# Token sums as two one-pass products of a high and a low part instead of one float32 product

**Trace summary.** The page is one execution under the profiler, slowest core; times in us unless marked ns, Lnnn a source line. Parts: engine busy times, 40 slices in busy tenths (PEclk is TensorE's granted clock), DMA queues, the critical chain, the costliest instruction groups (busy, mean ns, idle before and its releaser), DMA issues. The chain is left out here.

```text
span 1857.8 us, 33596 instructions
## 1 busy us (share of the span) xinstructions
PE 1845.5 (99%) x11685; PEld 1624.9 (87%) x11685; DVE 1185.5 (64%) x1925; ACT 993.7 (53%) x1610; POOL 667.5 (36%) x530
## 2 busy tenths in 40 slices
PE   9999999999999999999999999999999999999999
PEld 7999988887778899998889999888877789999887
DVE  6989821378754998941098998114787459999311
ACT  6444554575656544454474445546657564444642
POOL 2366611112511266631115666111216012666210
DMA  8433398888238633378874334988881485333885
GB/s 230 122 103 100 114 218 190 183 203 199 63 92 192 139 111 102 101 190 195 192 171 114 97 106 124 218 191 202 188 202 34 100 205 128 110 95 112 203 196 133
DMA packets 78087, 277.23 MB, mean 149 GB/s; under 512 B 8624, under 2 KB 10928, under 8 KB 77744
## 3 DMA queue, kind: packets, MB, share of 16 engines
q1 hardware_dynamic: 48960, 175.67, 30.4%
q0 software_dynamic: 28464, 98.05, 29.7%
q10 hardware_dynamic: 576, 2.36, 0.4%
HBM read 175.91 MB, written 2.10 MB: 96 GB/s over the span
## 5 line engine op out<-in xcount | busy, mean ns | idle before, releaser
L560 POOL DMA_DIRECT2D w_lo<-raw x179 | 153.9, 869 | 769.9 <-ACT w_lo L1258 730.8
L632 POOL TENSOR_TENSOR w_lo<-s_sum,w_hi 128x512 fp32r<-128x512 f32 x200 | 318.0, 1604 | 244.0 <-ACT w_hi L1306 244.0
L1257 ACT ACTIVATE w_hi<-raw 128x1024 fp32r<-128x1024 f32 x155 | 164.0, 1058 | 338.3 <-PE bank L688 322.9
L688 PE MATMUL bank<-t_hi,w_hi 128*128 128x256 f32 x1152 | 326.7, 284 | 2.1 <-DVE zf L1787 2.1
L688 PE MATMUL bank<-t_lo,w_hi 128*128 128x256 f32 x1152 | 326.0, 283 | 0.0
L688 PE MATMUL bank<-t_hi,w_lo 128*128 128x256 f32 x1152 | 325.9, 283 | 0.0
L688 PE MATMUL bank<-a_hi,w_hi 128*128 (+1 forms) x832 | 324.6, 390 | 0.0
L688 PE MATMUL bank<-a_lo,w_hi 128*128 (+1 forms) x832 | 323.8, 389 | 0.0
L1306 ACT ACTIVATE w_hi<-s_sum 128x512 fp32r<-128x512 f32 x216 | 127.7, 621 | 275.3 <-DVE s_sum L1769 269.4
L688 PE MATMUL bank<-a_lo,w_lo 128*128 (+1 forms) x704 | 273.9, 389 | 0.0
L1699 DVE TENSOR_TENSOR a_hi<-zf,a_lo (+1 forms) x88 | 64.0, 731 | 322.3 <-ACT a_lo L1366 322.2
(11 more groups left out here) (210 smaller groups left out, 3884.7 us busy)
## 6 DMA issues: line engine op xcount, KB each, us to landing
raw<-weights SPq DMA_DIRECT2D x326, 512.0 KB, 4.2
w_lo<-raw POOLq DMA_DIRECT2D x179, 512.0 KB, 6.2
x<-x_t SPq DMA_DIRECT2D x4, 512.0 KB, 7.1
t_lo<-t_sum POOLq DMA_DIRECT2D x4, 512.0 KB, 6.6
b_lo<-hn POOLq DMA_DIRECT2D x4, 512.0 KB, 7.3
mem<-mem_t ACTq DMA_DIRECT2D x2, 1024.0 KB, 7.1
out_t<-x SPq DMA_DIRECT2D x8, 256.0 KB, 2.1
const<-consts SPq DMA_DIRECT2D x1, 481.5 KB, 9.8
```

What stands on the lines that cost most here:

```text
L560: G.dma_start(w_lo[:, s], raw[:, s], accum_op=ALU.add).then_inc(w_ready[pos], 16)
L632: G.tensor_tensor(out=fast_weight(l, e, product, 0, True), in0=s_sum[i - 1][:, :], in1=fast_weight(l, e, product, 0, False).bitcast(f32), ...
L688: return nc.tensor.matmul(out_, lhsT, rhs, start=start, stop=stop, skip_group_check=True)
L1257: nc.scalar.activation(w_hi[:, s], raw[:, s], ACT.Copy).then_inc(w_hi_done, 1)
```

**Starting point.**

- time, median of 3 runs: 1859.97 us (1858.53 to 1861.17)
- profiled execution, its own time: 1859.6 us
- span in the profile: 1857.8 us
- granted TensorE clock: 1.0
- TensorE (PE) busy: 1845.5 us, 99% of the span
- VectorE (DVE) busy: 1185.5 us, 64%
- ScalarE (ACT) busy: 993.7 us, 53%
- GpSimd (POOL) busy: 667.5 us, 36%

**Computes.**

```python
def rms_norm(x, g):
    xf = x.astype(jnp.float32)
    y = xf * lax.rsqrt(jnp.mean(xf * xf, axis=-1, keepdims=True) + EPS)
    return (y * g.astype(jnp.float32)).astype(x.dtype)

for l in range(DEPTH):                                             # DEPTH = 2
    x = x + 0.5 * swiglu(rms_norm(x, ffn1_norm[l]), ...)           # feed-forward, d_ff 2816
    h = rms_norm(x, mix_norm[l])
    z = h @ w_in[l]                                                # sparse attention, pooling,
    ...                                                            # memory attention
    x = x + jnp.concatenate([y_attn, y_pool, y_mem], -1) @ w_out[l]
    x = x + 0.5 * swiglu(rms_norm(x, ffn2_norm[l]), ...)
```

**Modification.** The 128x512 tile of folded squares is split like the other operands: ScalarE copies it to a rounded fp32r tile (`round_sum`), VectorE subtracts that from the tile and leaves the rest in a second fp32r tile, and TensorE multiplies both with ones, one pass each, into the same bank. The matrix of ones is no longer part of the loaded constants; GpSimd sets it at the start, before the zeros that the first TensorE products wait for. `round_sum` stands in ScalarE's queue behind the squares and the first round-ahead of a stage: ahead of the round-ahead of the first slot (`round_ahead(l, base)`) in the feed-forward stages, behind that of the first slot and two DMA issues in the mixing stage.

```diff
+            G.memset(ones[:, :].bitcast(f32), 1.0).then_inc(zeros_ready, 1)
             G.memset(a_hi[:, 0:T].bitcast(f32), 0.0).then_inc(zeros_ready, 1)
...
             def token_sums(l, ph):
-                pe.wait_ge(consts_loaded, 16)
-                pe.wait_ge(ssq_ready, l * 3 + (ph + 1))
-                mm(bank[4][:, :], con(C_ONES, P),
-                   chunk(sq if ph == 1 else ffn_sq, 0)).then_inc(sum_done, 1)
+                pe.wait_ge(sum_hi_ready, l * 3 + (ph + 1))
+                mm(bank[4][:, :], ones[:, :], (mix_sum_hi if ph == 1 else ffn_sum_hi)[:, :], True, False)
+                pe.wait_ge(sum_lo_ready, l * 3 + (ph + 1))
+                mm(bank[4][:, :], ones[:, :], (mix_sum_lo if ph == 1 else ffn_sum_lo)[:, :], False, True)\
+                    .then_inc(sum_done, 1)
...
-                    last = mm(bank[2][:, i:i + 1], sq[:, i * P:(i + 1) * P], con(C_ONES, 1))
+                    last = mm(bank[2][:, i:i + 1], sq[:, i * P:(i + 1) * P], ones[:, 0:1].bitcast(f32))
...
-            pe.wait_ge(zeros_ready, 1)
+            pe.wait_ge(zeros_ready, 2)
             warm(WARM_FIRST)
...
+            def round_sum(l, ph):
+
+                act.wait_ge(ssq_ready, l * 3 + (ph + 1))
+                nc.scalar.activation((mix_sum_hi if ph == 1 else ffn_sum_hi)[:, :],
+                                     chunk(sq if ph == 1 else ffn_sq, 0),
+                                     ACT.Copy).then_inc(sum_hi_ready, 1)
...
             def ffn(l, e):
                 base, q = FFN_BASE[e], l * 2 + e
                 prepare(l, 2 * e, (G_FFN1, G_FFN2)[e], base - 1)
+                round_sum(l, 2 * e)
                 round_ahead(l, base)
                 root(l, 2 * e)
...
                 act.dma_start(wpool[:, :], pool_w[ds(l, 1), :, :].rearrange("a p n -> (a p) n"))\
                     .then_inc(pool_w_loaded, 16)
+                round_sum(l, 1)
                 round_ahead(l, MIX_BASE["iq"] + 1)
                 root(l, 1)
...
                 V.tensor_tensor(out=sums[:, 0:T], in0=sums[:, 0:T], in1=sums[:, T:2 * T],
                                 op=ALU.add).then_inc(ssq_ready, 1)
+                hi, lo = ((mix_sum_hi, mix_sum_lo) if ph == 1 else (ffn_sum_hi, ffn_sum_lo))
+                dve.wait_ge(sum_hi_ready, l * 3 + (ph + 1))
+                V.tensor_tensor(out=lo[:, :], in0=sums[:, 0:T], in1=hi[:, :].bitcast(f32),
+                                op=ALU.subtract).then_inc(sum_lo_ready, 1)
```

More of the change, by code:

```diff
@@ L90 @@
 C_ID = 0
-C_ONES = C_ID + P
-C_CAUSAL = C_ONES + P
+C_CAUSAL = C_ID + P
 C_SEL = C_CAUSAL + T
@@ L170, in build @@
     const = new("const", CONSTS)
+    ones = new("ones", P, f32r)
     par = new("par", LAYERS * PARAMS)
@@ L210, in build @@
     sq = place("sq", DC * T, a_lo_at + 14 * tile_b)
+    mix_sum_hi = place("mix_sum_hi", T, a_lo_at + 15 * tile_b, f32r)
+    mix_sum_lo = place("mix_sum_lo", T, a_lo_at + 16 * tile_b, f32r)
     zf = place("zf", FC * T, a_hi_at)
@@ L215, in build @@
     ffn_sq = hn
+    ffn_sum_hi = place("ffn_sum_hi", T, a_hi_at + 15 * tile_b, f32r)
+    ffn_sum_lo = place("ffn_sum_lo", T, a_hi_at + 16 * tile_b, f32r)
     t_sum = {name: place(f"{name}_sum", 4 * HALF, a_hi_at + (CLASSIC + 2 * j) * tile_b)
@@ L281, in build @@
     ssq_ready = sem("ssq_ready")
+    sum_hi_ready = sem("sum_hi_ready")
+    sum_lo_ready = sem("sum_lo_ready")
     sum_done = sem("sum_done")
@@ L2187, in _constants @@
     c[:, C_ID:C_ID + P] = np.eye(P)
-    c[:, C_ONES:C_ONES + P] = 1
     c[:, C_CAUSAL + T - P:C_CAUSAL + T] = np.where(p[None, :] <= p[:, None], 0, NEG)
```

**Predicted.** TensorE, busy 99% of the span, was taken as the bound. 2 x 1.1 + 3 x 0.3 - 0.4 = +2.7 us, about +3.2 with restarts, gave 1863.2 us, between 1860.8 and 1866.3.

**After the run.** The edit hardly moved the run time (+0.15%).

| | before | after |
|---|---|---|
| time, median of 22 runs | 1860.01 us | 1863.40 us |
| span in the profile | 1857.8 us | 1860.5 us |
| TensorE busy | 1845.5 us | 1845.8 us |
| VectorE busy | 1185.5 us | 1189.4 us |
| ScalarE busy | 993.7 us | 996.5 us |

The medians differ by 3.4 us, just short of 0.2%. The ratio of the runs, after to before, is 1.0015, with a 95% interval of 1.0009 to 1.0021, which is 1.7 to 3.9 us: a small slowdown, but clear of noise.

What follows compares the result with a forecast made beforehand.

Steps and rivals of the forecast that it cites:

- The saving per sum: At each of six token sums on TensorE: two one-pass products take about 0.46 us against 0.86, saving 0.40 us.
- The loss in a mixing stage: At the token sum of both mixing stages: low product ends near 371.7 us against 370.6, 1.1 us lost, twice.
- The step that blamed ScalarE's queue: Layer 0's mixing stage: folded tile done at 369.22 us, but ScalarE busy until 370.12, so rounding starts only then.
- The loss in a feed-forward stage: Three feed-forward stages: ScalarE idle, but rounding and subtraction end the sum at 944.8 us against 944.51, 0.3 us lost each.
- some tenths for restarts: TensorE restarting after a wait: adds some tenths of a us, taking the total from +2.7 to about +3.2 us.
- The sum: Whole kernel: two mixing losses, three feed-forward losses and the first stage's gain give +2.7 us, about +3.2 with restarts.
- The way to a larger slowdown: Feed-forward stages: waiting rounding delays next round-ahead and root about 1.4 us; reaching TensorE in three stages would give 1867.4 us.

**Why the prediction was right.**

**The main cause.** The kernel is slower, by 3.4 us in the medians, because TensorE, 99% busy, now waits in its queue for a rounding on ScalarE and a subtraction on VectorE that did not stand before the sum of squares earlier. The two one-pass products are cheaper than the float32 one, but in five of six stages the wait costs more than they save (in layer 0's mixing stage TensorE stands idle for 0.80 us before the first of them and for 0.23 us before the second). Product by product, the two traces put the loss at 1.12 and 1.14 us in the two mixing stages and at 0.37 to 0.41 in three feed-forward stages, against 0.41 won in the first stage: +3.0 us in all. With the same two products put 2 us later in TensorE's queue in those five stages, and everything else left as it is, no sum waited and the kernel took 1857.64 us, less than the 1860 before. With the split still made and TensorE on the float32 product, it took 1860.58.

**The saving per sum** was forecast as 0.40 us (0.86 us of float32 product less 0.46 for two one-pass products). Measured where nothing waits: 0.41, in the first stage and in all six with the products moved. (The pace of 0.23 us for one product, on which the forecast rests, can be read in the trace of before: products behind the sum start at 370.82, 371.05 and 371.29.) The Trainium skill, page "FP8 and Floating Point Precision", section "TensorE Precision Notes", says that a true float32 product makes four passes through the array. The trace agrees: 0.86 us against 0.23 for a one-pass product is a factor of 3.7.

**The loss in a mixing stage** was forecast as 1.1 us, from a chain that put the start of the low part's product at 371.45 us (its terms add up to 371.43, which changes nothing). It is 1.12 and 1.14: ScalarE rounds 0.8 us late, since it is still at a weight slot when the folded tile is done. The step that blamed ScalarE's queue holds: with the rounding ahead of that slot the stage lost 0.40 and 0.37 us.

**The loss in a feed-forward stage** was forecast as 0.3 us and some tenths for restarts; it is 0.37 to 0.41. The chain of rounding (0.63 us) and subtraction (0.69 us) is longer than the 0.5 us that TensorE took to reach the sum before. The restart behind each late sum costs about 0.1 us: the product behind the one that waited starts 0.34 us after it (370.38 - 370.04 in layer 0's mixing stage), not 0.23. The forecast put some tenths for restarts without a row to read them from; five of 0.1 us are what it added, so that term's size was a guess that came out.

**The sum** was forecast as +3.2 us. The six sums give +3.0 in both profiles of the changed kernel. The medians rose by 3.4 us, and the interval of the ratio, 1.7 to 3.9 us, holds both figures, so the times alone show nothing beyond the six sums; that 3.4 lies within 0.2 us of the forecast is partly luck. One shift beside the sums is still worth knowing. These lines are from late in layer 0's mixing stage, the first from the trace before, the other three from the trace after:

```profile
462.88 1.06 ACT L1257 ACTIVATE w_hi<-raw 128x1024 fp32r<-128x1024 f32 x1 [1.79 <-DMA raw<-weights]
...
464.69 1.06 ACT L1272 ACTIVATE w_hi<-raw 128x1024 fp32r<-128x1024 f32 x1 [3.87 <-DMA raw<-weights]
...
467.88 0.69 DVE L2066 TENSOR_TENSOR mk_sq<-kv 128x512 f32<-128x512 f32 x1 [1.26 <-ACT kv L1551]
...
476.48 1.06 PE L695 MATMUL bank<-t,const 128*32 128x512 f32 x8 [0.46 <-DVE z L2086]
```

A weight slot's DMA held ScalarE for 3.87 us in place of 1.79, VectorE then waited for ScalarE, and TensorE for VectorE. ScalarE's wait there is longer than before in all five profiles taken with the split, two of the changed kernel and three of its variants (2.5 to 3.9 us), and in all five layer 0 shifts by 0.35 to 0.52 us between the sum of the mixing stage and that of the feed-forward stage behind it. With the products put later it does so too, though there the shift came as two small delays at the starts of later projections, with no wait for VectorE. Whether the split brings it about, or the one profile of before was lucky, stays open. Between the same two sums of layer 1 the shift lies anywhere from -0.23 to +0.95 us, with 0.10 and 0.95 in the two profiles of the changed kernel itself, and the start of the kernel moved by 1.3 us between those two: that is chance.

**The way to a larger slowdown** that was named, a late root that reaches TensorE, did not happen. The root in layer 1's first feed-forward stage, before and after:

```profile
945.35 0.69 ACT L1247 ACTIVATE r<-bank,const 128x512 f32<-128x512 f32 x1
...
947.66 0.69 ACT L1262 ACTIVATE r<-bank,const 128x512 f32<-128x512 f32 x1
```

It began 947.66 - 943.78 = 3.88 us after the fold in place of 945.35 - 943.14 = 2.21, so 1.67 us later, where 1.4 was forecast. TensorE itself was only 0.4 us late by then, so the root came 1.3 us later against its work; but it needs the result only after two more slots of projection, and the profile shows no new wait for it. In the first stage the round-ahead that now waits behind the rounding was issued about 4 us later against TensorE's own work, and no wait came of it either.

**What to carry to other kernels.**

When a product on the bounding engine is made cheaper by a preparation on other engines, add up the chain from the last input to the prepared operands, with the queue of each engine in it, and compare it with the time until the bounding engine comes to the product. If the chain is longer, place the product further back in that engine's queue, where other work covers it, as far as those who need its result can wait: here the same change went from 3.4 us lost to 2.3 us won. The saving per product is read from a place where nothing waits.

**What was not expected of the hardware.**

What lands at the start differs between executions by enough to hide such a change in one profile. The first projection waits for x, whose four parts landed a median of 6.1 us after their issue in one profile of the changed kernel and 7.3 us in another; the projection began at 7.13 and at 8.34 us, 1.2 us apart, as much as one mixing stage loses. Late in layer 1's mixing stage TensorE waited 0.3 us for a weight slot's low part in the one and 1.8 us in the other. Up to the first sum the two profiles are 1.3 us apart, and late in that mixing stage 0.85 us more; that makes up the 2.1 us between their spans (1860.5 and 1862.6 us). The shifts at the six sums came back within 0.04 us.
